# A third buffer of squares and another order of the vector engine's work on the key tapes

### Which function is being tuned?

```python
def _rmsnorm(x, g):
    y = x * lax.rsqrt(jnp.mean(x * x, axis=-1, keepdims=True) + EPS)
    return y * g
...
hx = _modulate(_rmsnorm(xs, norm1_g[l]), sh1x, sc1x)   # h * (1 + scale) + shift
hc = _modulate(_rmsnorm(cs, norm1_g[l]), sh1c, sc1c)
...
z = jnp.einsum('bnd,de->bne', h, w_in)
q_raw, k_raw, v_raw, o_raw, g_raw, u_raw, vb_raw, ga_raw, gb_raw = jnp.split(z, IN_SPLITS, axis=-1)
qk = jax.nn.silu(_short_conv(jnp.concatenate([q_raw, k_raw], axis=-1), conv_w, conv_b))
```

### What was edited?

The squares get a third buffer, and ScalarE waits for the sum three units back instead of two. VectorE makes the third tape's remainders ahead of the first two `ada` tiles, which move behind product 8's evacuation (there six tiles now run in a row); one evacuation of the second tape moves behind the shift columns; and the first two evacuations of the third tape run before the last two `ada` tiles and the norm of the own columns.

```diff
-    sq = [sb_at("sq%d" % b, [P, UNIT], c0 + 5248 + 4096 * b) for b in range(2)]
+    sq = [sb_at("sq%d" % b, [P, UNIT], c0 + at) for b, at in enumerate((5248, 9344, 26112))]
...
-                if len(squared) >= 2:
-                    act.wait_ge(s["sq_used"], sq_steps(*squared[-2]))
-                go(sq[len(squared) % 2][:, 0:kts * w], raw_of(un)[:, 0:kts * w], ACT.Square).then_inc(s["sq_made"], 1)
+                if len(squared) >= 3:
+                    act.wait_ge(s["sq_used"], sq_steps(*squared[-3]))
+                go(sq[len(squared) % 3][:, 0:kts * w], raw_of(un)[:, 0:kts * w], ACT.Square).then_inc(s["sq_made"], 1)
...
-                q = sq[len(summed) % 2]
-                before = sq[(len(summed) + 1) % 2]
+                q = sq[len(summed) % 3]
+                before = sq[(len(summed) + 2) % 3]
...
             dve.wait_ge(s["silu_c"], 2)
-            ada_tiles(ADA_KEYS[:2])
             keys_low(2)
             both = B[7][:, 256:256 + 2 * KT]
-            for job in range(KJOBS, KJOBS + 3):
+            for job in range(KJOBS, KJOBS + 2):
                 evacuate(job)
...
-            for job in range(KJOBS + 3, 2 * KJOBS):
+            for job in range(KJOBS + 2, 2 * KJOBS):
                 evacuate(job)
                 if job == KJOBS + 3:
-                    ada_tiles(ADA_KEYS[2:6])
+                    ada_tiles(ADA_KEYS[:6])
             keys_low(3)
+            for job in range(2 * KJOBS, 2 * KJOBS + 2):
+                evacuate(job)
             ada_tiles(ADA_KEYS[6:8])
...
-            for job in range(2 * KJOBS, 3 * KJOBS):
+            for job in range(2 * KJOBS + 2, 3 * KJOBS):
                 evacuate(job)
```

### What did one profiled run look like?

The page is one execution under the profiler, slowest core; times in us unless marked ns, Lnnn a source line. Parts: engine busy times, 40 slices in busy tenths (PEclk is TensorE's granted clock), DMA queues, the critical chain, the costliest instruction groups (busy, mean ns, idle before and its releaser), DMA issues.

```text
span 446.9 us, 6906 instructions; the slowest of 8 cores (438.2 to 446.9 us)
## 1 busy us (share of the span) xinstructions
PE 409.8 (92%) x2058; PEld 309.0 (69%) x2058; DVE 345.3 (77%) x605; ACT 243.0 (54%) x356; POOL 0.2 (0%) x4
## 2 busy tenths in 40 slices
PE   5699799979999999999999999988886999999992
PEld 2578489979843444887358888786665888888871
DVE  1256718897989899888768949998868799899893
ACT  2455541535422739684471111695654877887772
POOL 0000000000000000000000000000000000000000
PEclk9999799999999999999999999998996999999998
DMA  6999668660899999998970887489999899999951
GB/s 180 317 331 307 202 201 276 203 181 0 232 336 330 287 334 335 336 339 269 311 257 4 235 279 250 174 245 304 333 305 300 257 298 339 341 336 309 335 206 47
DMA packets 33302, 116.90 MB, mean 262 GB/s; under 512 B 3953, under 2 KB 4209, under 8 KB 33266
## 3 DMA queue, kind: packets, MB, share of 16 engines
q1 hardware_dynamic: 33266, 116.47, 80.8%
HBM read 115.93 MB, written 0.52 MB: 261 GB/s over the span
## 4 chain that ended last, share of the span: by engine, by line
PE 71%; DVE 13%; issue 6%; DMA 4%; ACT 4%; DVEq 1%; SPq 0%; ACTq 0%
PE bank L511 45%; PE bank L533 14%; DVE xa_lo L1395 2%; DMA early<-wts 2%; PE bank L745 2%; DVE wlo L1352 2%; PE bank L682 2%; DMA raw<-wts 1%; ACT whi L1030 1%; DVE acc L1416 1%; ACT xa_hi L1068 1%; PE bank L551 1%; PE bank L801 1%; DMA vec<-vecs 1%; DVE junk L1375 1%
## 5 line engine op out<-in xcount | busy, mean ns | idle before, releaser
L1030 ACT CAST whi<-raw 128x1024 fp32r<-128x1024 f32 x106 | 110.2, 1052 | 64.9 <-PE bank L511 51.9
L1352 DVE TENSOR_TENSOR wlo<-raw,whi 128x1024 fp32r<-128x1024 f32 x106 | 126.8, 1221 | 22.6 <-ACT whi L1030 20.5
L511 PE MATMUL bank<-xa_hi,whi 128*128 128x396 f32 (+2 forms) x128 | 43.6, 341 | 3.9 <-DVE gT L1436 3.0
L511 PE MATMUL bank<-xa_hi,wlo 128*128 128x396 f32 (+2 forms) x128 | 41.4, 324 | 0.0
L511 PE MATMUL bank<-xa_lo,whi 128*128 128x396 f32 (+2 forms) x128 | 41.4, 323 | 0.0
L511 PE MATMUL bank<-whi,h2T_hi 128*128 128x512 f32 x88 | 35.7, 405 | 2.6 <-DVE h2T_lo L1911 2.6
L511 PE MATMUL bank<-wlo,h2T_hi 128*128 128x512 f32 x88 | 35.4, 402 | 0.0
L511 PE MATMUL bank<-whi,h2T_lo 128*128 128x512 f32 x88 | 35.2, 400 | 0.0
L533 PE MATMUL bank<-raw,hown 128*128 128x512 f32 x72 | 31.7, 592 | 0.0
L1375 DVE SCALAR_TENSOR_TENSOR junk<-raw,cBx 128x1024 bf16<-128x1024 f32 x19 | 22.7, 1220 | 11.6 <-DMA raw<-wts 11.5
L511 PE MATMUL bank<-P_hi,whi 128*128 128x512 f32 x80 | 31.5, 394 | 0.0
(11 more groups left out here) (339 smaller groups left out, 789.9 us busy)
## 6 DMA issues: line engine op xcount, KB each, us to landing
raw<-wts SPq DMA_DIRECT2D x153, 512.0 KB, 9.5
mid<-wts SPq DMA_DIRECT2D x29, 512.0 KB, 10.3
early<-wts SPq DMA_DIRECT2D x12, 512.0 KB, 9.2
raw<-xnat SPq DMA_DIRECT2D x10, 512.0 KB, 10.2
raw<-xtc SPq DMA_DIRECT2D x6, 396.0 KB, 10.4
gain<-gains SPq DMA_DIRECT2D x3, 512.0 KB, 11.6
raw<-xtc SPq DMA_DIRECT2D x4, 264.0 KB, 6.2
raw<-xtc SPq DMA_DIRECT2D x2, 512.0 KB, 7.3
```

The lines of the kernel that those rows point to most:

```text
L511: i = mm(dst, lhs[a], rhs[b], start=(first and step == 0), stop=(last and step == 2))
L1030: nc.scalar.copy(whi[n % NSPLIT][:, :], raw_of(un)[:, :]).then_inc(s["hi_made"], 1)
L1352: v.tensor_sub(lo[:, :], raw_of(un)[:, :], hi[:, :].bitcast(F32)).then_inc(made[PLACE[un][0]], 1)
```

### How long did it take before?

| what | value |
|---|---|
| time, median of 2 runs | 468.75 us (468.6 to 468.9) |
| profiled execution: its own time | 448.5 us |
| profiled execution: span of its slowest core | 446.9 us |
| spans of the eight cores | 438.2 to 446.9 us |
| TensorE busy | 409.8 us (92%) |
| VectorE busy | 345.3 us (77%) |
| ScalarE busy | 243.0 us (54%) |
| chain of waits: TensorE / VectorE / ScalarE / DMA | 71% / 13% / 4% / 4% |

### Did it help?

Run time went down by 0.96%.

The changed kernel takes 0.9904 of the time before (95% interval 0.9873 to 0.9936), which on 468.75 us is about 464.3 us, 4.5 us less (3.0 to 6.0). In many executions pairs of cores, or all of them, are granted about 0.92 of TensorE's clock instead of about 0.98 and take some 20 to 25 us longer; the ratios compare executions at equal clocks, which is why a profiled execution can be far shorter than the median time.

A forecast was written before the change was run, and what follows sets the result against it. TensorE was taken to set the pace, with VectorE nearly as busy; 2.3 us of vanished VectorE waits and a convolution start 0.2 us earlier made about 2.5 us of gain, so 466.2 us, range 463.6 to 468.8.

The forecast's parts named there:

- TensorE's largest wait, 3.0 us ahead of the fourth tape's key products, and the slow restart behind it go: Before the fourth tape's key products: 3.0 us wait and 1.56 us restart go; TensorE ends the keys some 4.5 us sooner.
- About 2.3 us of that reach the step where both engines meet: From 99 to 128 us VectorE's only waits on TensorE, 2.05 and 0.26 us, vanish, which keeps 2.3 us.
- part of TensorE's lead would become a wait on VectorE: At the step near 128 us, the other 2 us of TensorE's gain turn into waits on VectorE.
- The third buffer and the earlier halves give back about 1 us: ScalarE before the convolution: evacuations cost 0.8 us, buffer and earlier halves return about 1; convolution starts 0.2 us earlier.
- the one long wait of the first 130 us: TensorE's 3.0 us before the fourth tape's key products, on a third-tape evacuation, claimed as its one long wait there.
- Two load slots come free later and the norm starts 3 us late: Gate products after the third tape delay loads; norm and convolution some 3 us late, about 469.5 us; no separate chance given.

### Why the time came out inside the range, for another reason

The main cause of the gain is the third buffer of squares, the scratch into which ScalarE squares a unit of a tape and which it may fill again only when VectorE has added it: alone it gave 0.9899 of the time before (0.9862 to 0.9935), as much as the whole change with 0.9904 (0.9873 to 0.9936). The two evacuations that the forecast built on gave 1.0023 alone (0.9990 to 1.0056), and both moves of the order together, without the buffer, 1.0068 (1.0029 to 1.0107). The forecast of 466.2 us had the direction, and its range held the 464.3 us that the ratio gives; it had 2.5 us of gain where about 4.5 were measured, and gave them to the wrong part, so that the range held the time by luck and not for the forecast's reason.

- **TensorE's largest wait, 3.0 us ahead of the fourth tape's key products, and the slow restart behind it go.** Right as an event: with the two evacuations moved ahead of the norm and nothing else changed, the wait was gone and the first 24 key products took 2.93 us instead of 4.49.
- **About 2.3 us of that reach the step where both engines meet, since VectorE's two waits there vanish.** This step failed. With the evacuations alone VectorE's wait ahead of the last key evacuation (2.05 us on the slowest core) did go, but its wait at the meeting step grew from about 0.25 us to 1.5 or 3.1: TensorE was the late one there. The gates that TensorE needs come from VectorE's line norm, convolution, gate rows; they were complete no earlier than before, so TensorE reached the gates sooner and stood there for 0.9 to 3.1 us. The forecast did see that part of TensorE's lead would become a wait on VectorE, but priced it without the restart: behind the wait, the products from the gates to the running sums took 18.0 us (median) instead of 16.3. Of some 4.3 us that TensorE had gained by its key products, the wait took 1.9 (median) and the slow products 1.7.
- **The third buffer and the earlier halves give back about 1 us, so that the convolution starts 0.2 us earlier.** This is the term that was missed most: the convolution's first tap started at a median of 93.6 us instead of 97.6, 4.0 earlier. With two buffers ScalarE could not square the second tape's third unit before VectorE had added the first two, and so the tape went through both engines in turns, up to 4.17 us from one square to the next. TensorE waited for it twice (1.7 and 1.3 us) and, on seven of eight cores, ran at half clock behind it: a median of 30.7 us from the second tape's first product to the third tape's, against 26.9 to 27.1 in each kernel that has the third buffer. The forecast called the wait of 3.0 us ahead of the key products the one long wait of the first 130 us; the list of TensorE's waits from 40 to 130 us has another 3.0 us, in two pieces, for the second tape's remainders in the line below, and it was passed over.
- **The buffer's gain has two places.** With the buffer in the first two tapes only, cores at the higher clock took 440.8 us on average, against 443.5 before and 439.3 with the whole change. The rest, by difference, is the fourth tape, where VectorE's wait of 1.65 us for ScalarE's rounded unit goes (0.17 us behind its own sum is left), and with it the norm moves forward and the wait ahead of the key products shrinks without any change of order.
- **Two load slots come free later and the norm starts 3 us late.** This was the forecast's strongest case for a slower kernel, and it did not come with the whole change: the norm started 4.0 us earlier. With both moves of the order and two buffers the kernel did turn slower and the norm did start late, by 1.8 us (92.98 instead of 91.14, medians), but not through loads: VectorE stood for TensorE's shift columns instead (median 2.5 us, none before), as the two products with adaLN weights that used to fill that time had been moved behind.

The restart can be read from windows of the slowest core: before, TensorE was granted 0.50 of its clock from 52 to 54 us, behind the waits on the second tape, and 1.00 in the same stretch after the change. The Trainium skill, page "TensorE: Matmul & The Clock Gate", section "What's actually happening", has two levels for this clock, 1.2 GHz for an idle array and 2.4 GHz for a busy one; the 0.50 and 1.00 of these windows agree with it.

### What carries over to other kernels?

When two engines hand units to each other and one also waits for the other's by-product, such as a sum, count the buffers of the by-product: with one too few the engines take turns, and a third buffer (4 KB in each partition) was worth 1% here, more than either reordering of this kernel. Read the whole list of TensorE's waits in the stretch, and add up those that are split in two; price each with the slow products behind it. Before moving work to end a wait, ask what completes the next thing that TensorE needs: if that line does not get shorter, the wait only moves, and its restart moves with it.

### What was not expected of the hardware?

The same wait was followed by half clock on some cores and not on others of the same execution: after the change, six of the eight cores waited about 1.5 us or more for the gates and then took 18 us or more to the running sums, while two waited 1.5 us as well and took 16.4. So the price of one and the same wait changed by about 1.7 us from core to core.
